# Four cache tiles under way at a time, and the first output tiles prepared earlier

### What does this kernel compute?

```python
qa, ka, va, ga, qb, kb, vb, gb, ma, mb = split(rms_norm(x) @ w_in)     # 1024 x 8704 weights
# branch A: three head groups of dilated sliding-window attention, combined by softmax denominators
o_a = combine_groups(outs, lses)
# branch B: differential attention, two softmax maps per head, all cached positions
o_b = rms_norm(softmax(q1 k1) @ v - lam * softmax(q2 k2) @ v) * (1 - lam_init)
ya, yb = o_a * silu(ga), o_b * silu(gb)
m = sigmoid(ma) * (ya @ w_proj_a) + sigmoid(mb) * (yb @ w_proj_b)
y = x + m @ w_out
# outputs: y for prompt and sample, the new key and value rows, and the sample's caches moved on by 8 rows
```

### What does the change do?

Three things are done. In the sample stage SyncE waits, before each request for a key or value tile, until the request four before it has landed. At the start the fourth tile of x is asked for between the sixth and the seventh weight chunk, no longer after the constants. At the end GpSimd prepares branch A of output tile 0 one slot earlier and branch B ahead of that slot's splits, ScalarE's square of tile 0 moves ahead of its splits of that slot, and branch B of tile 1 (`square(1)`, `y_prepare_b(1)`, `y_b(1)`) moves ahead of the splits that follow.

```diff
+IN_FLIGHT = 4
@@ SyncE, start
             for k in range(4, KC):
                 load_chunk(0, k)
+                if k == 5:
+                    load_x(3)
@@ block_io
-                    if u == 0 and 3 <= i + 3 < TILES:
+                    if u == 0 and 4 <= i + 3 < TILES:
                         load_x(i + 3)
@@ SyncE, sample
+            sent = []
+
+            def paced():
+
+                if len(sent) >= IN_FLIGHT:
+                    sp.wait_ge(*sent[-IN_FLIGHT])
+
@@ load_keys
+                paced()
                 sp.dma_start(k_in[:, gg % NKS, j, :], rows_s(kk, 0)).then_inc(sk_in[gg % NKS][j], 16)
+                sent.append((sk_in[gg % NKS][j], 16 * slot_uses(gg, j)))
@@ load_values
+                paced()
                 sp.dma_start(v_in(vv), rows_s(vv, 1)).then_inc(sv_in[vv % NVS], 16)
+                sent.append((sv_in[vv % NVS], 16 * (vv // NVS + 1)))
@@ GpSimd
-                if gg == SLOTS - 1:
+                if gg == SLOTS - 2:
                     y_prepare_a(0)
+                if gg == SLOTS:
+                    y_prepare_b(0)
                 for q in (*splits_at(gg), *late_splits(gg)):
                     if not by_vector(q):
                         split_lo(*divmod(q, KC))
-                if gg == SLOTS:
-                    y_prepare_b(0)
@@
             y_prepare_a(1)
+            y_prepare_b(1)
             splits_of(range(Q_PB + NC + SPARE, Q_OUT + SPARE))
             for i in range(TILES):
-                if i + 1 < TILES:
-                    if i:
-                        y_prepare_a(i + 1)
+                if 0 < i < TILES - 1:
+                    y_prepare_a(i + 1)
                     y_prepare_b(i + 1)
@@ ScalarE
-                for q in splits_at(gg):
-                    split_hi(*divmod(q, KC))
                 if gg == SLOTS:
                     act.wait_ge(s_pu, 9 * DEC_B)
                     square(0)
+                for q in splits_at(gg):
+                    split_hi(*divmod(q, KC))
@@
+            square(1)
             for q in range(Q_PB + NC + SPARE, Q_OUT + SPARE):
                 split_hi(*divmod(q, KC))
@@
                 if i + 1 < TILES:
-                    square(i + 1)
+                    if i:
+                        square(i + 1)
                     move_y(0, i + 1)
@@ VectorE
             y_a(1)
+            y_b(1)
             splits_of(range(Q_PB + NC + SPARE, Q_OUT + SPARE))
@@
-                if i + 1 < TILES:
-                    if i:
-                        y_a(i + 1)
+                if 0 < i < TILES - 1:
+                    y_a(i + 1)
                     y_b(i + 1)
```

### Where does the old version spend its time?

How to read it: one execution, slowest core, us unless ns; L and a number is a source line. 1 busy time by engine, 2 the same in 40 slices (tenths; PEclk the granted TensorE clock), 3 DMA queues, 4 the chain that set the end, 5 groups by cost and what they waited for, 6 DMA issues and landing times.

```text
span 1731.6 us, 38772 instructions
## 1 busy us (share of the span) xinstructions
PE 1641.2 (95%) x14872; PEld 1406.5 (81%) x14872; DVE 723.8 (42%) x1788; ACT 602.0 (35%) x1405; POOL 664.3 (38%) x958
## 2 busy tenths in 40 slices
PE   6999888999999999999999999999999899999998
PEld 5888565778799999899998887777777788878787
DVE  5521556322174221642216463444354342478511
ACT  4422465422164221642217243334243344311300
POOL 5666110257452475524656131211221111466500
PEclk9999999999999999999999999999999999999999
DMA  5164710564814667344532789989899887755422
GB/s 159 56 221 160 251 51 0 164 202 170 272 50 135 205 232 245 116 158 163 195 114 70 257 274 297 309 281 320 277 317 310 279 284 236 256 182 177 151 91 79
DMA packets 184062, 336.27 MB, mean 194 GB/s; under 512 B 29969, under 2 KB 74130, under 8 KB 177746
## 3 DMA queue, kind: packets, MB, share of 16 engines
q1 hardware_dynamic: 143586, 221.68, 39.4%
q10 hardware_dynamic: 40304, 112.22, 19.2%
HBM read 294.05 MB, written 127.07 MB: 243 GB/s over the span
## 4 chain that ended last, share of the span: by engine, by line
PE 89%; issue 3%; DMA 2%; ACT 2%; DVE 2%; SPq 1%; POOL 1%; ACTq 0%; DVEq 0%; POOLq 0%
PE ps L2000 14%; PE ps L2002 14%; PE ps L2001 14%; PE ps L2052 5%; PE ps L2053 5%; PE ps L2054 5%; PE ps L2207 4%; PE ps L2151 4%; PE ps L2100 4%; PE ps L2171 3%; PE ps L2266 3%; PE ps L2249 2%; PE ps L2158 2%; PE ps L2121 2%; PE ps L1969 2%
## 5 line engine op out<-in xcount | busy, mean ns | idle before, releaser
L985 POOL TENSOR_TENSOR w_lo<-raw,w_hi 128x512 fp32r<-128x512 f32 x140 | 180.2, 1293 | 446.5 <-ACT w_hi L1195 445.9
L2000 PE MATMUL ps<-w_hi,hT 128*128 128x512 f32 x824 | 341.0, 414 | 2.0 <-POOL hT L972 1.0
L2002 PE MATMUL ps<-w_hi,hT 128*128 128x512 f32 x824 | 330.5, 401 | 0.0
L2001 PE MATMUL ps<-w_lo,hT 128*128 128x512 f32 x824 | 330.2, 401 | 0.0
L2000 PEld LDWEIGHTS ps<-w_hi,hT 128*128 128x128 f32 x824 | 206.2, 250 | 21.2 <-issue 1.4
L2052 PE MATMUL ps<-w_hi,hT 128*128 128x256 f32 x768 | 221.8, 289 | 1.6 <-issue 1.2
L2053 PE MATMUL ps<-w_lo,hT 128*128 128x256 f32 x768 | 217.2, 283 | 6.2 <-issue 6.2
L2002 PEld LDWEIGHTS ps<-w_hi,hT 128*128 128x128 f32 x824 | 206.5, 251 | 20.5
L2001 PEld LDWEIGHTS ps<-w_lo,hT 128*128 128x128 f32 x824 | 206.8, 251 | 18.1
L2054 PE MATMUL ps<-w_hi,hT 128*128 128x256 f32 x768 | 216.7, 282 | 0.0
L1195 ACT ACTIVATE w_hi<-raw 128x512 fp32r<-128x512 f32 x158 | 98.8, 629 | 200.2 <-DMA raw<-in_w_in 185.4
(11 more groups left out here) (233 smaller groups left out, 2863.1 us busy)
## 6 DMA issues: line engine op xcount, KB each, us to landing
out<-in_cache_a_kv ACTq DMA_DIRECT2D x29, 2040.0 KB, 9.3
k_in<-in_cache_b_kv SPq DMA_DIRECT2D x128, 256.0 KB, 3.8
v_in<-in_cache_b_kv SPq DMA_DIRECT2D x128, 256.0 KB, 6.2
raw<-in_w_in SPq DMA_DIRECT2D x104, 256.0 KB, 4.1
k_in<-in_cache_a_kv SPq DMA_DIRECT2D x104, 256.0 KB, 6.5
v_in<-in_cache_a_kv SPq DMA_DIRECT2D x104, 256.0 KB, 6.7
out<-in_cache_a_kv ACTq DMA_DIRECT2D x7, 2016.0 KB, 8.9
raw<-in_w_in ACTq DMA_DIRECT2D x40, 256.0 KB, 5.7
```

Source lines behind the costliest of these rows:

```text
L985: pool.tensor_tensor(lo, raw_of(q), hi.bitcast(F32), ALU.subtract).then_inc(lo_done, 1)
L2000: pe.matmul(z, hi, wh, start=first, stop=False)
L2001: pe.matmul(z, hi, wl, start=False, stop=False)
L2002: return pe.matmul(z, lo, wh, start=False, stop=last)
```

### How long did it take before?

| | |
|---|---|
| measured time, median of 3 | 1729.63 us |
| profiled execution, its own time | 1733.43 us |
| profiled execution, span | 1731.6 us |
| TensorE matmuls busy | 1641.2 us (95%) |
| VectorE, GpSimd, ScalarE busy | 723.8, 664.3, 602.0 us |
| chain that ended last, TensorE's share | 89% |
| DMA engines' busy share at 1050 to 1100 us | 0.92, at 309 GB/s |
| TensorE busy in these 50 us | 47.96 us |
| TensorE busy at 20 to 40 us | 15.09 us |
| TensorE busy at 1500 to 1550 us | 46.45 us |

### What was expected?

TensorE was taken to bound the kernel, busy for 1641.2 of 1731.6 us. The terms summed as 1729.6 - 5 - 1 - 2 - 1 + 2 = about 1722 us, 8 times in 10 between 1710 and 1732 us.

### Did it help?

New time over old: 1.022, so slower.

The changed kernel takes 1772.3 us (median of 4 runs, 1768.42 to 1776.35); the kernel before, run beside it, 1729.77 us. The ratio over all their runs is 1.022, with a 95% interval of 1.0185 to 1.0255 (the two medians alone give 1.025): 2.2% slower, where 0.4% faster was forecast.

What follows compares the result with a forecast made beforehand.

Steps and rivals of the forecast that it cites:

- a landing after some 3.2 us, 0.8 us a tile, still enough: Sample stage: with four tiles under way each lands some 3.2 us after its request, fast enough for the stream.
- a need of one tile per us: Sample stage: 464 tiles in some 465 us, from 969 to 1434 us, so one per us is needed.
- SyncE spent over 120 us of the stage waiting for buffers: Sample stage: SyncE's buffer waits of over 120 us, given as support that 0.8 us a tile is still enough.
- The other side: Sample stage: landings still about 4.4 us, some 20 us longer less slack, end near 1737 us; slower by over 0.2%: 0.15.
- Fewer collisions: Sample stage: little won on values' loads (2.6 us of waits); 1 us credited on 12.3 us of unexplained TensorE gaps.
- The end: End of sample stage: waits of 3.8 and 2.3 us mostly gone, 5 us; tile 1's branch B earlier, 1 us more.
- The start: Start: fourth tile of x asked for some 5 us earlier, against TensorE's 3.84 us idle weight load; net 2 us.
- the terms of the sample stage: Sample stage: late tiles may cost 2 us; 1 us credited for TensorE gaps that no engine explains.

### Why was the prediction wrong?

**The main cause.** Waiting before each of the 464 cache tiles until the one four back has landed makes the sample stage wait for its data. With this limit taken out and all else kept, the kernel took 1720.15 us, 0.9% less than the kernel before (ratio 0.9912), instead of 1772.3 us, 2.2% more. With five tiles the ratio was 1.0057, with eight 0.9939. The stream from first to last tile request took 561.6, 537.6, 497.0 and 506.8 us at four, five, eight and no limit, and 503.0 us in the kernel before, each read from one execution (that with eight was 14 us faster than its kernel's median).

**The step that failed: "a landing after some 3.2 us, 0.8 us a tile, still enough".** The prediction divided the landing time by four and compared the result with a need of one tile per us. Two terms of that were wrong. The landing took 4.1 us, not 3.2 (medians: 3.7 us for key tiles fetched by page, 4.1 and 4.2 for the others). And the division describes a stream that always has four under way. 4.1 / 4 = 1.03 us would even have been less than the 1.08 us a tile of the kernel before; measured were 1.21 us. Counted in the trace, 3.4 tiles were under way on average (464 tiles, 4.12 us each on average, in 561.6 us), not four. The need was off as well: the 464 requests of the kernel before took 503.0 us, not 465, as the 1434 us that the prediction took for their end is where the last key tile is transposed.

The stream isn't even: requests come in bursts of up to eight, when TensorE is done with a group of buffers. In the kernel before, counted in its trace, 317 of the 464 requests went out before the tile four back had landed, and up to 12 tiles were under way at a request; a limit of four puts off every one of these 317. A limit of five would put off 262, one of eight 108. These are SyncE's requests for part of the fifth sequence before the change (start, length, requests):

```profile
1243.74 5.41 SPq L861 DMA_DIRECT2D v_in<-in_cache_a_kv  x8
...
1252.84 4.41 SPq L851 DMA_DIRECT2D k_in<-in_cache_a_kv  x8
...
1279.15 8.78 SPq L851 DMA_DIRECT2D k_in<-in_cache_b_kv  x8
```

The same three bursts with four under way:

```profile
1271.98 8.10 SPq L874 DMA_DIRECT2D v_in<-in_cache_a_kv  x8
...
1283.51 7.94 SPq L862 DMA_DIRECT2D k_in<-in_cache_a_kv  x8
...
1311.40 8.76 SPq L862 DMA_DIRECT2D k_in<-in_cache_b_kv  x8
```

The first two bursts took 0.55 to 0.7 us a request and now take 1.0 us, as a request has to wait for a landing. The tiles read by page number need 1.1 us each with and without the limit (8.76 and 8.78 us for eight), so the time is not won back there. SyncE's waits for landings (193.7 us) are more than its waits for buffers had been (127.7 us, now 18.4 us), while its own work, the rest of the stream, is about as large as before (some 350 us of 561.6, before some 375 of 503.0). Values then come late, 33.6 us of waiting on TensorE where it was 2.6 us. With the page number read ahead of the wait the stream still took 561.3 us, so it isn't the order of SyncE's work within a request. That the bursts, and not another unevenness, make up the difference between 1.03 and 1.21 us is read from these traces; no run changed the bursts alone.

**"SyncE spent over 120 us of the stage waiting for buffers" was no slack.** The prediction took this time as room in which paced requests could be spread. But in it there is no free buffer, so no request can be brought forward into it; room would have been needed in the bursts, and there was none: 5.3 tiles were under way on average over busy and idle time together, and up to 12 at a request.

**The other side was seen, and priced too low.** The prediction's strongest rival had this mechanism: four tiles that still take 4.4 us to land, one tile in 1.1 us, the stage longer by "some 20 us less the slack", an end near 1737 us. Its own figures, 0.1 us more for each of 464 tiles, give 46 us and not 20. The landing came out shorter than 4.4 us, 4.1 us, and the time 35 us above 1737 us; the slack was not there to be subtracted, and the range (1710 to 1732 us) didn't reach even the rival's own end.

**Fewer collisions bought nothing that shows in the time.** 1 us was credited for gaps of TensorE that no engine explains, taken to be the program's own fetches behind the traffic. At their main line they came to 12.3 us before, 11.3 us with four under way, 12.6 us with eight and 15.9 us with no limit; over all lines to 19.7, 13.5, 16.9 and 24.0 us. If fewer tiles under way shortened them at all, it was by less than the waits for values grew, and what they are stays open.

**The end: right, and larger than said (6 us forecast).** The work after the last value product took 238.8 us instead of 247.5 us, and 238.9 us with no limit, with five and with eight, so this is the change of order itself. The wait of 3.8 us for branch A's first tile went; that for branch B's shrank from 2.3 to 1.3 us; the one for the low part of the transposed tile stayed (1.3 to 1.4 us). These waits are about half of the 8.7 us. The rest is TensorE's busy time, 231.9 to 227.5 us for the same work, at a mean granted clock of 0.96 before and 0.98 after. That the clock rose because the gaps went is likely, and wasn't tested by itself.

**The start: right (2 us forecast).** The fourth tile of x was asked for earlier, so its transposes begin at 25.0 us, not 27.9 us, and the weight load of TensorE idles 1.15 us ahead of them instead of 3.84 us, 2.7 us less. The first key request came at 959.0 to 964.6 us in seven kernels with the new start, at 968.6 us in the one profile of before, 4 to 10 us earlier. Whatever exceeds the 2.7 us isn't explained: programs that are equal up to this point differ by 5.6 us among themselves.

**Put together.** With both moves and no limit 1720.15 us were measured, 14 us less than the kernel before on that chip (1734.28 us); the forecast's sum without the terms of the sample stage was 8 us. The sum thus failed in the term of the sample stage, which was taken as +1 us (2 lost, 1 won) and measured over 50 us (1772.3 against 1720.15 us).

### What carries over to other kernels?

Size a limit on transfers under way by the bursts in which buffers come free, and not by the mean rate; here eight did no harm and five already cost, at a mean of 5.3 under way without a limit. Don't count the time that the requesting engine spends waiting for a buffer as slack for pacing, since nothing can be asked for in it. Ahead of such a change, take from the timeline how fast the requests of a burst follow each other, and compare that with the landing time over the depth.

### What did the runs show of the hardware?

Fewer tiles under way made each landing faster: 4.1 us at four, 5.0 at five, 5.7 at eight and 6.5 us without a limit for a 256 KB key tile of branch A. At four and five the whole was slower all the same, with 265, 275, 297 and 290 GB/s in the stage. The shortest landing of any key tile was 2.6 us at each of the four depths. What lies above it grew with the depth, which points to waiting behind other transfers; no run shows that by itself.

The Trainium skill, page "DMA: Bandwidth & Descriptors", section "Anatomy of one DMA — SWDGE (gpsimd) path", fits a request's time as about 2.0 us plus its bytes over 436 GB/s, with most of the fixed part in the completion. An estimate by it is 2.6 us for 256 KB. It is stated for GpSimd's requests and these are SyncE's; the shortest landing here is the same number.

TensorE's granted clock fell after its gaps. The changed kernel in stretches of 10 us (stretch and length, then busy us of TensorE, its weight loads, VectorE, ScalarE, GpSimd, then granted clock, DMA share, GB/s):

```profile
1062.00:1072.00 10.00, 10.00 (x219) 7.99 (x218) 4.23 (x8) 2.25 (x5) 1.28 (x1) 1.00 0.87 278
1072.00:1082.00 10.00, 6.19 (x82) 3.65 (x80) 1.42 (x2) 1.19 (x2) 0.00 (x0) 0.90 0.70 230
1082.00:1092.00 10.00, 7.78 (x160) 4.99 (x156) 4.15 (x13) 2.91 (x5) 0.00 (x0) 0.76 0.79 261
1092.00:1102.00 10.00, 8.53 (x68) 7.04 (x69) 4.25 (x8) 5.33 (x14) 3.87 (x14) 0.66 0.86 272
1102.00:1112.00 10.00, 10.00 (x200) 8.06 (x199) 3.39 (x8) 2.09 (x4) 1.94 (x5) 1.00 0.84 270
```

In the first and the last stretch TensorE is busy without a gap, at the full 2.4 GHz (1.00). In the second it is busy for only 6.19 us, as it waits for values (6.6 us from 1060 to 1100 us), and the mean clock is still 0.90; in the next two, with 7.78 and 8.53 us busy, it is 0.76 and 0.66, that is, a good part of the time at the lower level of 1.2 GHz. The whole stage, before and after, in the same columns:

```profile
970.00:1484.00 514.00, 477.65 (x8996) 406.75 (x8998) 227.60 (x564) 189.47 (x341) 99.88 (x264) 0.99 0.89 294
```

```profile
966.00:1536.00 570.00, 505.62 (x9007) 417.19 (x9005) 227.52 (x564) 190.15 (x341) 101.44 (x266) 0.94 0.83 265
```

TensorE's busy time for the same work rose by 28 us, half of what the stage grew. Read by itself that looks like a second cause. It is at most a small one: with one of three passes of the gate products left out at four tiles under way, TensorE was busy for 443.3 us only, at a clock of 0.89, and the stream was 7 us shorter. At that rate, 7 us for 62, the 28 us are worth about 3 us, an estimate. The Trainium skill, page "TensorE: Matmul & The Clock Gate", section "Part 1: The HAM clock gate", says that the throttled state is the default and that activity releases it; the rows above agree, from 1.00 to 0.66 and back. So this stage, bound by its data, hides most of such a loss inside waits that it has anyway.
